# Reordered starts, constants, sample decays and a state copy in an eight-core hybrid decoder layer

### What is the reference?

```python
def rmsnorm(x, w):
    r = lax.rsqrt(jnp.mean(x * x, axis=-1, keepdims=True) + EPS)
    return (x * r) * w

def mixer(h, ssm0, ssd_buf0, cf_buf0, ...):
    proj = h @ w_in
    z, xbc, dt, cf_a, cf_g = jnp.split(proj, [s1, s2, s3, s4], axis=-1)
    xbc, ssd_buf = causal_dwconv(xbc, ssd_buf0, ssd_conv_w, ssd_conv_b)
    xs, Bm, Cm = jnp.split(jax.nn.silu(xbc), ...)
    dt = jax.nn.softplus(dt + dt_bias); A = -jnp.exp(a_log)
    y, ssm = ssd_scan(xs, dt, A, Bm, Cm, ssm0)     # decays are exp(sums of dt * A)
    y = rmsnorm((y + d_skip * xs) * jax.nn.silu(z), ssd_norm_w)
    u, cf_buf = causal_dwconv(cf_a * jax.nn.sigmoid(cf_g), cf_buf0, cf_conv_w, cf_conv_b)
    u = jax.nn.silu(layernorm(u, cf_ln_w, cf_ln_b))
    return jnp.concatenate([y, u], axis=-1) @ w_out, ssm, ssd_buf, cf_buf
```

### Which lines change?

In the start, the squares and sums of the third x tile (tile 2) go ahead of the first GEMM tile, and those of tiles 3, 4 and 5 get new places between the GEMM tiles. VectorE scales four x tiles before it casts the constants and negates A. The matmul and the exponential of the sample decays (`decq`) leave `dt_sums_m` and `dt_exps` and come one main strip later. The DRAM copy of the old state is issued behind the scan's last pieces, which is where the z strips run.

```diff
+STAT_AT = {(0, 0): 3, (0, 3): 4, (1, 1): 5}
@@ pe_program
             pe.matmul(pb[7][:, 0:NCH * H], lhsT=ones_f[0:CH, :], rhs=dA, start=True, stop=True).then_inc(*mm_done.post("decC"))
+
+        def decay_q():
             E.wait_ge(dve_wrote, "rhs_q")
             take(6, act_wrote, "decq")
             pe.matmul(pb[6][:, :], lhsT=ones_f[0:TS, :], rhs=rhs_q.rearrange("p q h -> p (q h)"), start=True, stop=True).then_inc(*mm_done.post("decq"))
...
         stat(0)
         stat(1)
+        stat(2)
         for t in range(3):
             for i in range(4):
                 prefix_tile(16 + i, t)
-                if t < 2 and i in (0, 1 + t):
-                    stat(2 + 2 * t + min(i, 1))
+                if (t, i) in STAT_AT:
+                    stat(STAT_AT[t, i])
             dt_tile(t)
...
         for s in ORDER[2:]:
             main_strip(s)
+            if s == ORDER[2]:
+                decay_q()
@@ act_program
+        def decay_q():
             E.wait_ge(mm_done, "decq")
             act.activation(out=decq.rearrange("p q h -> p (q h)"), in_=pb[6][:, :], func=AF.Exp).then_inc(*act_wrote.post("decq"))
...
-        square(1)
-        root0(1)
+        for j in range(1, 3):
+            square(j)
+            root0(j)
         for t in range(2):
             for i in range(4):
                 prefix_copy(16 + i, t)
-                if i in (0, 1 + t):
-                    square(2 + 2 * t + min(i, 1))
-                    root0(2 + 2 * t + min(i, 1))
+                if (t, i) in STAT_AT:
+                    square(STAT_AT[t, i])
+                    root0(STAT_AT[t, i])
             dt_out(t)
...
             if n_ == 1:
                 dt_exps()
+            if n_ == 3:
+                decay_q()
@@ dve_program
-        normalise(0)
-        normalise(1)
+        for j in range(4):
+            normalise(j)
         E.wait_ge(cm_in, 0)
         dve.tensor_copy(out=cmb[:, 0:512], in_=cm[:, 0:512]).then_inc(*dve_wrote.post("consts"))
...
-        for j in range(2, NPN):
+        for j in range(4, NPN):
             normalise(j)
@@ sp_program
             sp.dma_start(out=o_x[s], in_=stx[n_ % 2]).then_inc(*stx_out[n_ % 2].post(s))
-            if n_ == 12:
-                sp.dma_start(out=o_cf_old, in_=st_cf_old).then_inc(*old_out.post(0))
...
         for at in left:
             for p in at:
                 piece(*p)
+        sp.dma_start(out=o_cf_old, in_=st_cf_old).then_inc(*old_out.post(0))
         for e in stage_end:
             E.wait_ge(stage_end[e], 3)
```

### Where does the old version spend its time?

The page is one execution under the profiler, slowest core; times in us unless marked ns, Lnnn a source line. Parts: engine busy times, 40 slices in busy tenths (PEclk is TensorE's granted clock), DMA queues, the critical chain, the costliest instruction groups (busy, mean ns, idle before and its releaser), DMA issues.

```text
span 2524.3 us, 41749 instructions; the slowest of 8 cores (2510.4 to 2524.3 us)
## 1 busy us (share of the span) xinstructions
PE 2388.1 (95%) x15900; PEld 1493.0 (59%) x15900; DVE 1238.2 (49%) x1693; ACT 847.5 (34%) x1606; POOL 627.1 (25%) x798
## 2 busy tenths in 40 slices
PE   5899998899999999999799998999999999999995
PEld 3576555456555655556456665666666666666663
DVE  3687555555555554537833335544431134432456
ACT  3665545222222222226530003544420044410443
POOL 0000000554554554622222222010101110111223
PEclk9999999999999999999999999999999999999997
DMA  9553365332333332413245544444444544445813
GB/s 216 112 123 59 56 110 84 87 89 72 97 88 69 92 86 71 99 41 60 50 88 113 116 94 71 78 71 77 71 68 70 80 72 78 72 58 84 136 19 142
DMA packets 114085, 215.88 MB, mean 86 GB/s; under 512 B 26400, under 2 KB 63392, under 8 KB 113824
## 3 DMA queue, kind: packets, MB, share of 16 engines
q0 software_dynamic: 44496, 136.02, 32.1%
q1 hardware_dynamic: 69392, 77.18, 10.4%
HBM read 319.53 MB, written 33.04 MB: 140 GB/s over the span
## 4 chain that ended last, share of the span: by engine, by line
PE 85%; DVE 6%; issue 3%; DMA 3%; ACT 2%; POOL 1%; SPq 0%; ACTq 0%; DVEq 0%; POOLq 0%
PE pb L463 56%; PE pb L790 10%; PE pb L683 10%; PE pb L810 1%; DMA arena<-xT 1%; DVE work L1430 1%; PE pb L623 1%; DMA o_x<-work 1%; PE pb L620 1%; PE pb L656 1%; DVE arena L1516 1%; PE pb L660 1%; DVE work L1266 1%; POOL work L1685 1%; PE pb L610 1%
## 5 line engine op out<-in xcount | busy, mean ns | idle before, releaser
L463 PE MATMUL pb<-arena,wsl 128*128 128x363 bf16 (+5 forms) x10080 | 1603.4, 321 | 51.1 <-ACT work L1085 11.3
L463 PEld LDWEIGHTS pb<-arena,wsl 128*128 128x128 bf16 x10080 | 984.8, 99 | 646.1 <-issue 87.6
L1266 DVE SCALAR_TENSOR_TENSOR work<-work,prm_s 128x1120 f32<-128x1120 bf16 (+2 forms) x304 | 415.9, 1370 | 467.7 <-ACT work L1157 329.5
L790 PE MATMUL pb<-arena,wsl 128*128 128x363 bf16 (+1 forms) x1728 | 266.9, 318 | 0.5 <-DVE arena L1506 0.5
L683 PE MATMUL pb<-arena,work 128*128 128x342 bf16 (+1 forms) x1984 | 249.3, 284 | 5.5 <-DVE work L1378 5.5
L790 PEld LDWEIGHTS pb<-arena,wsl 128*128 128x128 bf16 x1728 | 168.9, 98 | 98.1 <-issue 0.8
L1141 ACT CAST work<-pb 128x364 bf16<-128x364 f32 (+1 forms) x172 | 79.4, 465 | 418.0 <-PE pb L463 403.3
L683 PEld LDWEIGHTS pb<-arena,work 128*128 128x128 bf16 x1984 | 163.1, 98 | 85.8 <-issue 11.9
L1491 DVE TENSOR_TENSOR arena<-arena,pb 128x362 f32<-128x362 f32 (+2 forms) x144 | 75.2, 531 | 229.1 <-PE pb L790 203.5
L1547 POOL DMA_DIRECT2D wsl<-w_up x86 | 45.5, 529 | 495.5 <-PE pb L463 466.4
L1600 POOL TENSOR_TENSOR work<-work,arena 128x512 f32<-128x512 f32 x64 | 76.1, 1189 | 217.1 <-ACT work L1027 195.1
(11 more groups left out here) (212 smaller groups left out, 2157.3 us busy)
## 6 DMA issues: line engine op xcount, KB each, us to landing
wsl<-w_in POOLq DMA_DIRECT2D x92, 512.0 KB, 6.3
wsl<-w_up POOLq DMA_DIRECT2D x86, 512.0 KB, 6.3
work<-st_ssm SPq DMA_DIRECT2D x64, 256.0 KB, 2.9
o_sssm<-work SPq DMA_DIRECT2D x64, 256.0 KB, 2.7
wsl<-w_out POOLq DMA_DIRECT2D x32, 512.0 KB, 6.0
wsl<-w_down POOLq DMA_DIRECT2D x32, 352.0 KB, 4.3
arena<-xT SPq DMA_DIRECT2D x20, 448.0 KB, 6.8
arena<-xT SPq DMA_DIRECT2D x16, 545.0 KB, 6.6
```

The costliest lines, as they stand in the source:

```text
L463: x = pe.matmul(pb[bank][:, 0:n], lhsT=w[:, k, :], rhs=rhs(k), start=(first and k == 0), stop=(last and k == nk - 1))
L790: x = pe.matmul(pb[b][:, 0:n], lhsT=w[:, k, :], rhs=gv[:, half * nb + k, a:a + n], start=(half == 0 and k == 0), stop=(half == 1 and k == ...
L1266: x = dve.scalar_tensor_tensor(out=dst[:, 0:n], in0=src[:, i:i + n], scalar=w[:, i:i + 1], in1=dst[:, 0:n], op0=ALU.mult, op1=ALU.add)
```

### What were the times without the change?

| what | value |
|---|---|
| median of 3 runs (lowest to highest) | 2524.98 us (2524.76 to 2531.57) |
| the profiled execution, its own time | 2525.37 us |
| its span on the slowest core (all cores) | 2524.3 us (2510.4 to 2524.3) |
| TensorE busy (matmul) | 2388.1 us, 95% |
| VectorE busy | 1238.2 us, 49% |
| ScalarE busy | 847.5 us, 34% |
| GpSimd busy | 627.1 us, 25% |
| chain that ended last: TensorE, VectorE, issue, DMA, ScalarE | 85%, 6%, 3%, 3%, 2% |

### Did it help?

Change in run time: -0.5%.

The changed kernel takes 2513.8 us in the median, against 2526.6 us for the kernel before in the same series; the ratio is 0.995, with a 95% interval of 0.9935 to 0.9966. That is faster by 0.5%, about 12.6 us (8.6 to 16.4 by the interval). In some executions, among them those of the last two experiments, one die ran at a lower clock; these medians and all ratios leave such executions out (with them the medians are 2515.25 and 2529.86 us), and of those two experiments only cores 0 to 3 are read. The profiled execution took 2513.46 us.

A forecast was written before the change was run, and what follows sets the result against it. TensorE was taken to bound the kernel in all three places changed. Minus 12.9 (copy), minus 6.5 (decays) and plus 1 (start) sum to minus 18.4 us; with 1 us given back, 2507.5 us, between 2500 and 2516.

The forecast's parts named there:

- The copy: Main strips: moving the old state's copy behind the scan closes a 10.98 us TensorE gap and some 2 us slow matmuls, minus 12.9 us.
- my reason that TensorE never waited for weights while the copy ran: Behind the scan: the copy costs nothing, as TensorE never waited for weights while it ran before and no later transfer is awaited soon.
- The decays: Main strips: one strip later the decay matmul's bank is free, saving its 4.22 us wait and slow matmuls behind, minus 6.5 us.
- The start: Start: gains nothing; one more GEMM tile (2.4 us) comes after the fourth x tile's arrival, 1.47 us wait goes, plus 1 us.
- a later wait of 1.47 us: Start: TensorE's wait of 1.47 us before the third token tile goes, set against 2.4 us for one more tile.
- The stages behind: Behind the main strips: a TensorE gap that closes should come off the end; no term for the scan or later stages.
- the 1 I had given back: Whole kernel: 1 us given back from the minus 18.4 us sum, for other cores whose gaps may be smaller.

The follow-up runs named there:

- the last two experiments: Changed kernel with two more decay matmuls ahead of the scan, then with 3.25 more; profile only, scan 500.3 and 502.1 us (cores 0 to 3).

### Why was the prediction right on the main strips and too hopeful in front of and behind them?

**The main cause.** The kernel became faster because two gaps of TensorE in the main strips closed: the stretch from the third decay-sum matmul (a mark in the main strips that both kernels have) to the scan's first piece fell from 186.3 to 168.5 us (means of eight cores), 17.8 us. With the copy of the old state moved alone, that stretch was 175.5 us: the copy is worth 10.8 us of it, and the later decays, which I didn't run alone, the other 7.0. Some 8 us of it did not come off the end: about 3 us were lost in the start and about 5 us in the stages behind the main strips.

**The copy: right.** The copy stood ahead of small state stores on one queue, ScalarE waited for such a store, its banks stayed full and TensorE stood still. I forecast 12.9 us for this: 10.98 us of standstill and 2 of slow matmuls. It was 10.8 in the mean of the cores. The rows were those of core 3, the slowest; before the change the standstill was 10.0 to 11.5 us on four cores, which were the four slowest, but 6.1 to 6.7 us on the other four. With the copy moved alone the stretch is 175.5 us on all of them, which takes 12.8 us from the four and 8.8 from the others. So 12.9 was right for the cores that set the time, and 2 us too much for the mean, where I allowed 1. That the copy would cost nothing in its new place held: it took 25.2 us there, TensorE waited for no weights, and the stretch in which it runs took 191.3 us against 191.1. The mechanism shows in the trace before: the small state store issued behind the copy landed after 26.8 us, where such a store takes 5.7 us in the median of that trace. The Trainium skill, in DMA: Bandwidth & Descriptors, section Queues, rings and completion order, says that each DMA engine takes the descriptors of one queue in ring order and goes round between queues. The trace agrees: the store was held behind the copy, and the weight tiles of another queue landed around the same time, though after 16.4 to 25.1 us instead of 6.3. So my reason that TensorE never waited for weights while the copy ran was weaker than it looked: the copy slowed the weights, and TensorE stood still for its banks until the first late tile had landed. In the new place no weight tile is issued while the copy runs.

**The decays: right.** The matmul of the sample decays waited for a bank that is free one strip later. I forecast 6.5 us, 4.22 of wait and 2.3 of slow matmuls behind it, and it was 7.0. Not in my sum was the matmul itself, which took 2.04 us at a granted clock of 0.50 behind its wait, and 1.12 us without it. ScalarE loads its exponential table once more, as I said, and then another one back (25 table loads on core 3 instead of 23); TensorE waits for nothing in that stretch.

**The start: right in sign, too small.** I forecast a loss of 1 us; the same decay-sum mark, behind the start, moved from 257.1 us by 3.1 with the whole change, by 2.6 with the new start alone, and came back to 257.4 us when the old start was put back. With the new start alone the mean of the cores' spans grew by 3.1 us. My step was that one more GEMM tile behind the fourth x tile costs 2.4 us and a later wait of 1.47 us pays most of it back. Counted from that x tile to the small matmuls that close the third token tile, the order cost some 1.5 to 2.3 us (41.9 and 42.0 us with the new order, 39.7 to 40.4 with the old one, medians of the cores). The 1.47 us was read from core 3 and didn't pay: on six of the other seven cores that wait had been under half a microsecond. With the sums of that x tile one GEMM tile later, so that two tiles instead of one fill the wait, the mark came to 258.4 us. What the third x tile's early sums are worth by themselves wasn't tried.

**The stages behind: the step that failed.** The prediction held that a gap of TensorE that closes comes off the end, and it put nothing down for what the stages behind would do. The scan, which the change does not touch, took 503.6 us instead of 500.2, with the same matmuls and the same waits, and the stages after it another 1.4 us. Moving the copy alone is enough for it: the scan then took 504.8 us, and the cores' spans fell by 4.9 us in the mean, where the stretch had lost 10.8; with the new start alone it stayed at 500.4. What differs is the clock: the short scans, 498.5 to 501.1 us, spend 10.2 to 17.1 us at TensorE's lower level of 1.2 GHz, the long ones, 503.8 to 505.2 us, 23.9 to 27.3 us. Behind one and the same wait of 1.31 us for VectorE, the same 16 matmuls took 4.29 us with the whole change, and 2.64 us when two repeated matmuls, 1.7 us of work, stood ahead of the scan.

Which scans are long goes with the moment at which TensorE enters the scan, counted against the clock's own falls. On all 31 cores where the first fall comes 6.5 to 7.6 us behind the scan's first piece the scan was short, on all 25 where it comes earlier or later it was long. Counted from the program's start the moment doesn't decide it: with the old start put back, two cores entered the scan at 426.0 and 426.1 us and took 504.8 and 500.9 us. The Trainium skill says in TensorE: Matmul & The Clock Gate, section What's actually happening, that the clock gate's timing runs freely and does not restart with the kernel; the trace agrees as far as these two cores go. All 16 cores of the two kernels that keep the copy, and so its pause, in the main strips came to the scan at a good moment, and 9 of the 32 cores of the four that move it with nothing added. With the two repeated matmuls all four cores read (0 to 3) did, with 2.8 us of such work two of four. Why the pause leads to a good moment was not shown, and the 1.3 us by which the last stretch grew (1383.3 to 1384.6) were not traced to single falls.

**The size.** I forecast 2507.5 us, 17.5 below the 2524.98 measured first, and the range went up to 2516. The changed kernel took 2513.8 us against 2526.6 in the same series, a gain of 12.6 by the ratio, which goes by the slowest core. In the mean of the cores the gain was 9.9, 7.5 short of the 17.4 that I forecast in all: 4.8 us lost in the stages behind that I had at nothing, 2.1 more than forecast in the start and 2.1 less from the copy, less the 0.5 that the decays gave over and the 1 I had given back. That the time still fell into the range is owed to its width, not to the sum.

### What carries over to other kernels?

A large transfer that nobody waits for soon belongs on its queue behind the small ones that gate an engine, and in a place where few weights are under way; here moving one copy was worth 10.8 us, and in its new place it cost nothing. Where an engine must wait for data in program order, leave it the work that needs none of it: one GEMM tile more ahead of the wait gave back 1.9 us on core 3, where the data came at the same time in both kernels. Size a gap on all the cores: here the copy was worth 12.8 us on four and 8.8 on the others. And when an untouched stage of a TensorE-bound kernel changes by half a per cent, compare its instruction counts, waits and granted clock before looking for a cause in the change.

### What did the runs show of the hardware?

Waits of TensorE as short as 1.31 us can be followed by a fall of the granted clock from 2.4 to 1.2 GHz, which cost 1.65 us on the next 16 matmuls of 363 columns. Whether the fall came went with the moment and not with the wait: the same scan, with the same matmuls and the same waits, took between 498.5 and 505.2 us on the 56 cores read of the eight kernels, in step with the time from its first piece to the clock's first fall (6.5 to 7.6 us in the short scans, 5.3 to 6.4 or 8.6 to 8.7 in the long ones). With 1.7 us more work ahead of it, it was shorter by 3.3 us in the mean of cores 0 to 3 (503.6 to 500.3).

On core 3 a copy of 3.4 MB from DRAM to DRAM held up the transfers issued behind it for some 20 us, on its own queue (a small store landed after 26.8 us instead of 5.7) and on another one (a weight tile of 512 KB after 25.1 us instead of 6.3).
